# Scan scores as pairs of 64-row products, taken later in each chunk

### What does this kernel compute?

```python
def mlstm_scan(q, k, v, li, lf):          # chunks of 128 tokens, 4 heads, q and k of 64 per head, v of 128
    def step(carry, xs):
        ...
        s_mat = jnp.einsum('bhtk,bhsk->bhts', qc, kc) * jnp.exp(log_d - m_t[..., None])
        num = jnp.einsum('bhts,bhsv->bhtv', s_mat, vc) + \
            scale_inter[..., None] * jnp.einsum('bhtk,bhkv->bhtv', qc, c_st)
        den = jnp.sum(s_mat, axis=-1) + scale_inter * jnp.einsum('bhtk,bhk->bht', qc, n_st)
        h_out = num / jnp.maximum(jnp.abs(den), jnp.exp(-m_t))[..., None]
        ...

def mixer_sublayer(x, ...):
    ...
    ht = h_fwd + h_bwd                      # both directions use the same q and k
    ht = ht * lax.rsqrt(jnp.mean(ht * ht, axis=-1, keepdims=True) + EPS)
    ...
    return x + jnp.einsum('bse,ed->bsd', mix, w_out)

def expert_choice_sublayer(x, ...):
    logits = jnp.einsum('nd,de->ne', tokens, w_router)
    affinity = jax.nn.softmax(logits, axis=-1)
    gate, idx = lax.top_k(affinity.T, cap)  # then 16 experts, each on its chosen tokens
    ...
```

### What does the change do?

The scores of chunks 2 to 9 use the 64 rows of their head alone. Two heads of a pair stand on the two halves of the rows, and the odd heads' scores are written to columns 384 to 511 of banks 2 and 4, which hold numerators in their first columns. For this, TensorE waits for `ht_done` of the round's chunk. The scores move behind the router's products and the first half of the left projection. For chunk 2 they move behind two half projections. VectorE takes the product with `E` in four pieces, and takes it behind `head_mix`.

```diff
--- before.py
+++ after.py
@@ -405,6 +405,10 @@
             return m >= NS
 
         LATE = NS - 1
+
+        def score(h):
+
+            return psum[:, 0, h * P:(h + 1) * P] if h % 2 == 0 else psum[:, 2 + h - h % 2, 3 * P:4 * P]
 
 
         def by_half(h):
@@ -1551,10 +1555,18 @@
                 dve.wait_ge(S["s_ps"], n + 1)
                 if n >= 1:
                     dve.wait_ge(S["num_ps"], n)
-                for dr in range(2):
-                    i = dve.tensor_tensor(d["SD"][:, H * dr:H * dr + H, :], psum[:, 0, :]
-                                          .rearrange("p (h t) -> p h t", h=H), d["E"][:, n % 2, H * dr:H * dr + H, :],
-                                          ALU.mult)
+                if n < 2:
+                    for dr in range(2):
+                        i = dve.tensor_tensor(d["SD"][:, H * dr:H * dr + H, :], psum[:, 0, :]
+                                              .rearrange("p (h t) -> p h t", h=H), d["E"][:, n % 2, H * dr:H * dr + H, :],
+                                              ALU.mult)
+                else:
+                    even = psum[:, 0, :].rearrange("p (h t) -> p h t", h=H)[:, 0::2, :]
+                    odd = psum[:, 2:6:2, 3 * P:4 * P]
+                    for dr in range(2):
+                        for half, src in ((0, even), (1, odd)):
+                            i = dve.tensor_tensor(d["SD"][:, H * dr + half:H * dr + H:2, :], src,
+                                                  d["E"][:, n % 2, H * dr + half:H * dr + H:2, :], ALU.mult)
                 i.then_inc(S["sd_done"], 1)
 
             def out_low(k):
@@ -1764,8 +1776,6 @@
                         heads_low(0)
                         out_low(6)
                         out_low(7)
-                    if n + 1 < NT:
-                        decayed_scores(n + 1)
                     head_sums(n)
                     conv_low(n)
                 if 2 <= n < NT:
@@ -1773,6 +1783,8 @@
                 if 1 <= n < NT:
                     head_roots(n)
                     head_mix(n)
+                    if n + 1 < NT:
+                        decayed_scores(n + 1)
                 if 1 <= n <= NS:
                     residual(n - 1, 0)
                 if 2 <= n < NT:
@@ -1999,9 +2011,16 @@
                 pe.wait_ge(ld[n % 2], 16 * NLD * (n // 2 + 1))
                 if n >= 1:
                     pe.wait_ge(S["sd_done"], n)
-                for h in range(H):
-                    mm = pe.matmul(psum[:, 0, h * P:(h + 1) * P], d["kTs"][:, n % 2, h // 2, :],
-                                   d["qz"][:, n % 2, h, :], start=True, stop=True)
+                if n < 2:
+                    for h in range(H):
+                        mm = pe.matmul(psum[:, 0, h * P:(h + 1) * P], d["kTs"][:, n % 2, h // 2, :],
+                                       d["qz"][:, n % 2, h, :], start=True, stop=True)
+                else:
+                    pe.wait_ge(S["ht_done"], n)
+                    for h in range(H):
+                        rows = slice(64 * (h % 2), 64 * (h % 2) + 64)
+                        mm = pe.matmul(score(h), d["kTs"][rows, n % 2, h // 2, :], d["qz"][rows, n % 2, h, :],
+                                       start=True, stop=True)
                 mm.then_inc(S["s_ps"], 1)
 
             def transpose_rows(m, h):
@@ -2199,16 +2218,14 @@
                 if n == 1:
                     transpose_heads(0)
                 if n == 2:
-                    scores(3)
                     transpose_heads(1)
                     transpose_rows(0, 0)
                 if n >= 2:
                     transpose_rows(n - 2, 1)
-                if n + 1 < NT and n != 2:
-                    scores(n + 1)
                 if n == 1:
                     project(0, 0, 0, 4)
                     project(0, 1, 0, 4)
+                    scores(2)
                     project(0, 0, 4, KD)
                 elif n <= NT:
                     project(n - 1, 0, 0, 2)
@@ -2216,6 +2233,8 @@
                     logit_products(n - 2)
                 if 2 <= n <= NT:
                     project(n - 1, 0, 2, 4)
+                if 2 <= n and n + 1 < NT:
+                    scores(n + 1)
                 if n >= 2:
                     logits(n - 2)
                 if n == NT - 1:
```

### Where does the old version spend its time?

The page is one execution under the profiler, slowest core; times in us unless marked ns, Lnnn a source line. Parts: engine busy times, 40 slices in busy tenths (PEclk is TensorE's granted clock), DMA queues, the critical chain, the costliest instruction groups (busy, mean ns, idle before and its releaser), DMA issues.

```text
span 1290.5 us, 25142 instructions
## 1 busy us (share of the span) xinstructions
PE 1251.5 (97%) x9776; PEld 1028.5 (80%) x9828; DVE 904.8 (70%) x1294; ACT 742.7 (58%) x1081; POOL 322.5 (25%) x316
## 2 busy tenths in 40 slices
PE   8999999999999999879999999999999999999994
PEld 7868996666687888678988888888889888988892
DVE  6462122442487555979878887988798889888887
ACT  7645322222345454467667767766776667667764
POOL 2512221010143331151233213231313131223040
PEclk9999999999999999989999999999999999999997
DMA  8231544360279774189999999999999999999996
GB/s 275 67 123 50 167 144 129 118 178 13 91 223 275 212 213 132 64 298 354 338 304 312 322 333 295 312 326 333 295 319 336 316 302 315 342 307 307 296 350 271
DMA packets 242032, 314.76 MB, mean 244 GB/s; under 512 B 16096, under 2 KB 206048, under 8 KB 241968
## 3 DMA queue, kind: packets, MB, share of 16 engines
q1 hardware_dynamic: 226576, 268.54, 63.1%
q0 software_dynamic: 15392, 45.36, 11.9%
HBM read 274.41 MB, written 39.44 MB: 243 GB/s over the span
## 4 chain that ended last, share of the span: by engine, by line
PE 89%; DVE 5%; ACT 2%; issue 2%; DMA 1%; SPq 0%; POOL 0%; ACTq 0%; DVEq 0%; POOLq 0%
PE psum L2277 23%; PE psum L2138 15%; PE psum L2284 11%; PE psum L2300 9%; PE psum L2105 8%; PE psum L1989 7%; PE psum L2318 4%; PE psum L2309 4%; PE psum L2051 1%; PE psum L2270 1%; DVE elo L1836 1%; PE psum L2056 1%; PE psum L2247 1%; ACT yt L1266 1%; PE psum L1969 1%
## 5 line engine op out<-in xcount | busy, mean ns | idle before, releaser
L1836 DVE TENSOR_TENSOR elo<-eraw,ehi 128x2048 bf16<-128x2048 f32 x192 | 433.3, 2284 | 1.2 <-POOLq L832 1.2
L1236 ACT ACTIVATE ehi<-eraw 128x2048 fp32r<-128x2048 f32 x192 | 362.2, 1902 | 23.3 <-PE psum L2318 18.0
L2277 PE MATMUL psum<-xc,ehi 128*128 128x320 f32 x2048 | 330.3, 313 | 3.5 <-DVE gu L1849 2.0
L2277 PEld LDWEIGHTS psum<-xc,ehi 128*128 128x128 f32 x2048 | 302.3, 188 | 5.2 <-issue 2.2
L2284 PE MATMUL psum<-xb,elo 128*128 128x160 bf16 x2048 | 163.9, 233 | 0.0
L1849 DVE TENSOR_REDUCE gu<-psum 128x320 f32<-128x640 f32 x128 | 105.1, 821 | 78.9 <-PE psum L2284 78.7
L2284 PEld LDWEIGHTS psum<-xb,elo 128*128 128x128 bf16 x2048 | 138.5, 98 | 13.1
L2138 PE MATMUL psum<-hn_nar,wnar 128*128 128x512 bf16 (+1 forms) x748 | 141.2, 343 | 1.2
L2300 PE MATMUL psum<-ehi,hc 128*128 128x512 f32 x512 | 132.6, 406 | 0.0
L2138 PEld LDWEIGHTS psum<-hn_nar,wnar 128*128 128x128 bf16 x768 | 73.0, 98 | 63.0 <-issue 4.5
L2300 PEld LDWEIGHTS psum<-ehi,hc 128*128 128x128 f32 x512 | 95.1, 188 | 22.2
(11 more groups left out here) (298 smaller groups left out, 1658.5 us busy)
## 6 DMA issues: line engine op xcount, KB each, us to landing
eraw<-in_w_gate_dram SPq DMA_DIRECT2D x64, 1024.0 KB, 9.3
eraw<-in_w_up_dram SPq DMA_DIRECT2D x64, 1024.0 KB, 9.4
eraw<-in_w_down_dram SPq DMA_DIRECT2D x64, 1024.0 KB, 12.6
wraw<-in_w_in_dram SPq DMA_DIRECT2D x12, 1024.0 KB, 7.5
negm<-negm_d SPq DMA_DIRECT2D x10, 512.0 KB, 7.3
v<-v_d SPq DMA_DIRECT2D x18, 256.0 KB, 4.4
xa<-in_x_sample_dram SPq DMA_DIRECT2D x8, 512.0 KB, 7.3
xs<-in_x_sample_dram SPq DMA_DIRECT2D x8, 512.0 KB, 5.0
```

What stands on the lines that cost most here:

```text
L1236: act.activation(f["ehi"][:, j % RING, :], f["eraw"][:, raw_slot(s, j), :], ACT.Copy).then_inc(S["ehi"], 1)
L1836: dve.tensor_tensor(f["elo"][:, j % RING, :], f["eraw"][:, raw_slot(s, j), :], f["ehi"][:, j % RING, :].bitcast(F32), ALU.subtract).then_i ...
L2277: pe.matmul(o[:, 0:2 * NC], hi[:, k, c], x[:, k, :, :].rearrange("p a t -> p (a t)"), start=(k == 0), stop=False, skip_group_check=True)
```

### What were the times without the change?

| what | number |
|---|---|
| median of three runs | 1291.66 us |
| the profiled execution, and its span | 1292.19 us, 1290.5 us |
| TensorE products, share of the span | 1251.5 us, 97% |
| VectorE, share of the span | 904.8 us, 70% |
| TensorE's share of the chain that ended last | 89% |
| VectorE, decayed scores, one of 128x512 | 687 ns, two in 1.28 us |
| VectorE, product into `stage`, 128x256 | 0.42 us |
| VectorE, head roots and mix, round 3 | 414.45 to 418.10 us |
| VectorE, residual's left half, round 3 | 418.02 to 418.70 us |
| TensorE, transposes of that half, round 3 | 419.63 us |

### What did the forecast say?

The prediction took TensorE to set the scan's pace. A loss of 3.8 us in round 1 plus a net 2 us in seven later rounds made 5.8 us, giving 1297.4 us, range 1293.8 to 1299.8 us.

### What happened to the run time?

New time over old: 1.0064, so slower.

The change makes the kernel slower. It takes 1300.57 us (median of six runs, 1299.39 to 1301.65) against 1291.76 us for the kernel before on the same chip. The ratio is 1.0064, with a 95% interval of 1.0055 to 1.0074. The profiled execution took 1301.65 us, the longest of the six. Over all runs of this document the kernel before took 1292.17 us (median of 23 executions); the ratios of the experiments refer to these.

The account below looks back on a forecast made before the run.

Parts of the forecast that it names:

- That TensorE would stop in round 1 at the scores of chunk 2: Round 1: TensorE arrives at about 380.2 and stands still 3.4 us for chunk 1's heads' sums, done at 383.6.
- That the decayed scores would hold the numerators behind it: Round 1: decayed scores, now behind the heads' mix, end at about 390.3; chunk 2's numerators, at 386.42 before, follow them.
- That round 1 would lose 3.8 us: Round 1: numerators of chunk 2 follow the decayed scores at about 390.3 instead of 386.42, losing some 3.8 us.
- That a chunk's scores would take 0.27 us less on half the rows, 2.2 us in all,: Scores on TensorE: eight on half rows take about 0.55 us, not 0.81, saving 0.27 us for each of eight chunks.
- That each later round would wait about 0.55 us for the residual's left half: Rounds 2 to 8: decayed scores, about 1.4 us, use up 0.9 us slack; TensorE waits some 0.55 us a round.
- The forecast of 0.3 net: Rounds 2 to 8: 0.55 us wait against 0.27 saved, a net loss of 0.3 us a round, 2 us in seven.

### Why was the prediction right in its direction and wrong in its size?

The prediction said slower, by 5.8 us, to 1297.4 us, within 1293.8 to 1299.8. The kernel took 1300.57 us, 8.8 us more than before. The direction was no luck, as both waits came where they were forecast; the time lies 0.8 us above the range.

**The main cause is two waits of TensorE that the new order makes: one long stop in round 1, and a short one in each later round.** With chunk 2 scored as before (form, place and order), the kernel took 1296.29 us, 4.3 us less. With the decayed scores of the later rounds also put behind the residual's left half, it took 1292.55 us, 3.7 us less again and the same as the kernel before within the interval (ratio 1.0005, 0.9996 to 1.0014). What is left may be a new wait of 1.4 us in round 2.

- *That TensorE would stop in round 1 at the scores of chunk 2* was right. The trace shows a wait of 4.05 us for the heads' sums, where 3.4 was forecast. VectorE took the sums behind two weight splits, as read from the rows of before. Some 0.6 us of the wait belong to the profiled execution, in which VectorE was held up by a late load.
- *That the decayed scores would hold the numerators behind it* was right as well, and hidden by the first wait in the trace. With the wait for the sums taken away alone, the kernel still took 1301.25 us: the numerators then stood 3.51 us for the decayed scores, and round 1 lost 3.68 us.
- *That round 1 would lose 3.8 us* failed; it lost 5.57 us in the profiled execution. The sum let the numerators follow the decayed scores and had TensorE in full clock. Behind the stop the granted clock was 0.51 for 3.3 us, the lower level of 1.2 GHz, and the scores and 24 products took 7.69 us where 6.22 are needed in full clock. The products, not the decayed scores, were the last to end, by 0.85 us. The Trainium skill, page "TensorE: Matmul & The Clock Gate", section "HAM oscillation — how this bites in real kernels", says that a wait between bursts of products can leave the next burst at the lower clock. The trace agrees, with 0.51 behind the 4.05 us stop. Of the other 0.9 us of the miss, 0.6 is VectorE's delay in this execution, and 0.3 is rounding: the forecast's own figures, added up, give 4.1 us. With the wait for the sums taken away the 3.68 us are close to the forecast, but the clock's price came one round later, where the numerators took 3.53 us in place of 1.87. No run kept the stop and changed the clock alone, so how much of the loss is the clock is read from traces.
- *That a chunk's scores would take 0.27 us less on half the rows, 2.2 us in all,* failed. The products themselves came near it: 0.64 us in place of 0.88, where 0.55 in place of 0.81 was forecast. But their edges gave 0.18 us back, and a round of 17.25 us became one of 17.20 when the decayed scores no longer held it up. With the same order and all scores in the old form the kernel took 1292.39 us, against 1292.55. The step that failed scaled the price of a pass from a group of 16 like passes, and put nothing for the change to and from 64 rows. The Trainium skill, page "TensorEngine Tiling (Array Packing)", section "Key Properties", says that a change of the tiling mode drains TensorE. The trace is in line with it, with 0.08 and 0.10 us more at the two edges; that it is the drain and nothing else was not isolated.
- *That each later round would wait about 0.55 us for the residual's left half* was nearly right. The transposes start 0.44 us late, and a round is 0.45 us longer. The forecast's own figures, 1.4 us of work against a slack of 0.93, give 0.47. The forecast of 0.3 net was low because it took off the saving of 0.27 that did not come. Round 2 lost only 0.11 us.

So the profiled execution shows three misses, all one way. Round 1 lost 1.8 us more than forecast. The seven later rounds lost 2.8 us where 2.0 was forecast: 1.5 us of saving were not there (7 times 0.22), and the waits were 0.7 us shorter in all. And 1.0 us lies outside these rounds, where the prediction had nothing: 0.3 us ahead of the scan and 0.75 us behind it, the latter seen in no other trace. That execution took 1.1 us more than the median of its kernel, which fits delays of its own. The range was too narrow at its upper end: it counted the saving as sure and no clock at all.

### What carries over to other kernels?

An operation that moves later on the engine that sets the pace brings its own waits to that place, and the work on the other engine that takes its result may have to move with it. Write down the slack of each counter in the first rounds, not only in the steady ones. When a wait is taken away and the time stays, look whether the next counter in line has taken its place: here 4.05 us for the sums became 3.51 us for the decayed scores. Price a smaller product with its two edges: four products that became 0.24 us shorter saved 0.05 us a round. And compare the profiled execution with the median before reading its delays as the change's: here it was the longest of six, and one of its waits stands in no other trace.

### What did the runs show of the hardware?

- Behind a stop of TensorE of 4.05 us its granted clock was 0.51 for 3.3 us, and behind one of 3.51 us it was 0.54 for 3.5 us: about half speed, 1.2 GHz. The work behind the first took 1.47 us more than in full clock; behind the second, numerators that take 1.87 us took 3.53 us.
- Shorter stops did not always do this. Behind one of 1.41 us in round 2 the granted clock stayed at 1.00. Ahead of the last router products TensorE waited 1.34 us both before and after the change; behind it the granted clock was 1.00 before and 0.52 after, so the length of a stop alone did not decide it.
- With products over 64 rows between products over 128 rows, the step into them was 0.08 us longer and the logits behind them took 0.10 us more. For eight records of scores this took back three quarters of what they saved.
- Cutting two products of VectorE of 128x512 into four of 128x256, with one source spread over two banks, made the group only a little longer: 1.41 us in place of 1.28.
